# Expert layers' second part: the routing matrix loaded for three expert tiles at once

## The edit

The routing matrix in DRAM gets one more row i (129 in place of 128), so that three tiles can be read from e = 126 on. `wt` becomes two places of three tiles in place of three of two, the same size in SBUF. A load reads three tiles (runs of 3 x 64 floats, 768 bytes) in place of two (512 bytes), and there are 43 of them in each layer in place of 64. It is issued by `load_gates`, behind the loads of v and gl, and once the product of tile e (e = 1, 4, 7, ...) is done it loads tiles e + 5 to e + 7; before, the load for tiles e + 6 and e + 7 was issued between those of v and gl when the product of tile e (e even) was done. The added row is filled by one more small store for each of the six half tiles.

```diff
+WT = 3
-        wt, gl = late("wt", [P, NU // 2, 2 * DT, 2, P // 2]), late("gl", [P, NU, SD])
+        wt, gl = late("wt", [P, NU // WT, 2 * DT, WT, P // 2]), late("gl", [P, NU, SD])
...
-        wt_loaded = [sem(f"wt{q}_loaded") for q in range(NU // 2)]
+        wt_loaded = [sem(f"wt{q}_loaded") for q in range(NU // WT)]
...
+                    if n == 0:
+                        sp.dma_start(w_dram[t, half, :, P], wb[:, half, 0]).then_inc(w_stored[half], 16)
+
+                def load_gates(q, e):
+                    n = q % NU // WT
+                    sp.dma_start(wt[:, n].rearrange("p b i t -> p b (i t)"),
+                                 w_dram[:, :, :, bass.ds(e, WT)].rearrange("b h j i t -> j (b h) (i t)")).then_inc(wt_loaded[n], 16)
...
                     sp.dma_start(vr[:, q], v_tab[bass.ds(e * P, P), :]).then_inc(v_loaded[q], 16)
-                    if q % 2 == 0:
-                        sp.dma_start(wt[:, q // 2].rearrange("p b i t -> p b (i t)"),
-                                     w_dram[:, :, :, bass.ds(e, 2)].rearrange("b h j i t -> j (b h) (i t)")).then_inc(wt_loaded[q // 2], 16)
                     sp.dma_start(gl[:, q], gelu_dram[bass.ds(e, 1)].rearrange("a j t -> (a j) t")).then_inc(gl_loaded[q], 16)
...
                     load_v(q, e + NU)
+                    if q % WT == 1:
+                        load_gates(q - 1, e + (NU - 1))
...
-                            sp.wait_ge(w_stored[half], 16 * PIECES * DT)
+                            sp.wait_ge(w_stored[half], 16 * (PIECES + 1) * DT)
...
                     if e >= ET - NU:
                         load_v(e - (ET - NU), e - (ET - NU))
+                        if (e - (ET - NU)) % WT == 0:
+                            load_gates(e - (ET - NU), e - (ET - NU))
...
-                        act.wait_ge(w_stored[hh % 2], 16 * PIECES * (hh // 2))
+                        act.wait_ge(w_stored[hh % 2], 16 * (PIECES + 1) * (hh // 2))
...
-                    dve.wait_ge(wt_loaded[e % NU // 2], 16 * (e // NU + 1))
+                    dve.wait_ge(wt_loaded[e % NU // WT], 16 * (e // NU + 1))
...
-                    v.tensor_tensor(parts(pf[e % NH]), parts(gl[:, e % NU]), wt[:, e % NU // 2, :, e % 2], ALU.mult).then_inc(pf_made, 1)
+                    v.tensor_tensor(parts(pf[e % NH]), parts(gl[:, e % NU]), wt[:, e % NU // WT, :, e % WT], ALU.mult).then_inc(pf_made, 1)
...
-    w_dram = dram("routing", [TT - 1, 2, P, P, P // 2])
+    w_dram = dram("routing", [TT - 1, 2, P, P + 1, P // 2])
```

## The computation

```python
def peer_ffn(h, w_q, keys, u_tab, v_tab):          # v_tab: 16384 experts x 1024
    s = einsum(h @ w_q, keys)                      # 8 heads, two halves of 128 keys
    s_top, i_top = lax.top_k(s, 16)                # in each half
    best, pos = lax.top_k(cand, 16)                # of the 256 sums
    idx = i_a * 128 + i_b                          # 128 experts for each token
    gate = softmax(best)
    act = gelu(einsum('thkd,td->thk', take(u_tab, idx), h))
    return einsum('thkd,thk->td', take(v_tab, idx), gate * act)
```

## Baseline

| | |
|---|---|
| time, median of 3 runs | 3309.3 us (3306.87 to 3312.51) |
| span of the profiled execution | 3305.3 us |
| TensorE (PE) busy | 3189.0 us, 96% |
| TensorE weight loads (PEld) busy | 2745.2 us, 83% |
| VectorE (DVE) busy | 2607.8 us, 79% |
| GpSimd (POOL) busy | 2052.8 us, 62% |
| ScalarE (ACT) busy | 1161.1 us, 35% |
| moved by DMA | 856.31 MB in 364075 packets, mean 259 GB/s |

### Its profile

How to read it: one execution, slowest core, us unless ns; L and a number is a source line. 1 busy time by engine, 2 the same in 40 slices (tenths; PEclk the granted TensorE clock), 3 DMA queues, 4 the chain that set the end, 5 groups by cost and what they waited for, 6 DMA issues and landing times. The chain is left out here.

```text
span 3305.3 us, 57051 instructions
## 1 busy us (share of the span) xinstructions
PE 3189.0 (96%) x21428; PEld 2745.2 (83%) x21428; DVE 2607.8 (79%) x4810; ACT 1161.1 (35%) x1786; POOL 2052.8 (62%) x1304
## 2 busy tenths in 40 slices
PE   8998998899999999999999898999999999999998
PEld 3445887699999999888888777999999998888886
DVE  8583664589998886689899765899988866888997
ACT  0113544233334443333333423333344333333333
POOL 1122444377785655788888603777855568888884
PEclk9999998999999999999999999999999999999999
DMA  9750002377787887999999623777878889999995
GB/s 336 279 207 29 3 4 98 121 255 262 256 280 240 308 323 290 378 348 344 360 352 342 215 83 129 255 265 255 277 249 306 317 296 377 346 347 361 349 342 179
DMA packets 364075, 856.31 MB, mean 259 GB/s; under 512 B 32969, under 2 KB 201393, under 8 KB 355538
## 3 DMA queue, kind: packets, MB, share of 16 engines
q1 hardware_dynamic: 278610, 542.98, 47.3%
q0 software_dynamic: 85248, 310.42, 26.2%
HBM read 750.46 MB, written 102.81 MB: 258 GB/s over the span
## 5 line engine op out<-in xcount | busy, mean ns | idle before, releaser
L1804 PE MATMUL peer_acc<-peer_hhi,peer_uhi 128*128 128x384 f32 x2048 | 697.1, 340 | 8.4 <-POOL peer1same_ulo L2004 4.5
L1804 PE MATMUL peer_acc<-peer_hlo,peer_uhi 128*128 128x384 f32 x2048 | 686.2, 335 | 0.0
L2004 POOL TENSOR_TENSOR peer1same_ulo<-peer_u,peer_uhi 128x1024 fp32r<-128x1024 f32 x128 | 311.7, 2438 | 192.1 <-ACT peer_uhi L1884 190.7
L2004 POOL TENSOR_TENSOR peer0same_ulo<-peer_u,peer_uhi 128x1024 fp32r<-128x1024 f32 x128 | 311.7, 2438 | 191.9 <-ACT peer_uhi L1884 191.1
L1880 ACT ACTIVATE peer_gel<-peer_acc 128x384 f32<-128x384 f32 x256 | 125.7, 491 | 768.9 <-PE peer_acc L1804 768.9
L1804 PEld LDWEIGHTS peer_acc<-peer_hhi,peer_uhi 128*128 128x128 f32 x2048 | 386.3, 189 | 11.4 <-POOL peer1same_ulo L2004 5.8
L1804 PEld LDWEIGHTS peer_acc<-peer_hlo,peer_uhi 128*128 128x128 f32 x2048 | 386.2, 189 | 1.0 <-issue 0.5
L2035 POOL TENSOR_TENSOR peer0lsame_vlo<-peer0l_v,peer0l_vhi 128x1024 fp32r<-128x1024 f32 x128 | 310.3, 2424 | 85.6 <-ACT peer0l_vhi L1919 85.2
L2035 POOL TENSOR_TENSOR peer1lsame_vlo<-peer1l_v,peer1l_vhi 128x1024 fp32r<-128x1024 f32 x128 | 310.2, 2424 | 85.4 <-ACT peer1l_vhi L1919 84.7
L2067 DVE SCALAR_TENSOR_TENSOR peer_acc<-peer_row,peer_p_g,peer_acc 128x1024 f32<-128x1024 f32 x254 | 325.1, 1280 | 36.1 <-DMA peer_row<-in_pe_v,peer_idx 36.1
L1804 PE MATMUL peer_acc<-peer_hhi,peer0same_ulo 128*128 128x384 f32 x1024 | 343.7, 336 | 0.0
(11 more groups left out here) (453 smaller groups left out, 6892.7 us busy)
## 6 DMA issues: line engine op xcount, KB each, us to landing
peer_u<-in_pe_uT SPq DMA_DIRECT2D x256, 512.0 KB, 5.8
peer0l_v<-in_pe_v SPq DMA_DIRECT2D x128, 512.0 KB, 6.0
peer1l_v<-in_pe_v SPq DMA_DIRECT2D x128, 512.0 KB, 6.1
activations<-peer_gel SPq DMA_DIRECT2D x256, 192.0 KB, 6.1
rw_g<-in_ada POOLq DMA_DIRECT2D x60, 512.0 KB, 5.4
routing<-peer0m_wb SPq DMA_DIRECT2D x24, 1024.0 KB, 8.3
peer0l_wt<-routing SPq DMA_DIRECT2D x64, 384.0 KB, 7.5
peer0l_gl<-activations SPq DMA_DIRECT2D x128, 192.0 KB, 7.1
```

Source lines behind the costliest of these rows:

```text
L1804: mm = pe.matmul(ub[e % 2][:, 0:SD], a, h[:, k, 0:SD], start=(n == 0), stop=(n == 3 * KT - 1))
L2004: g.tensor_tensor(ulo[:, q].rearrange("p k e -> p (k e)"), u[:, q].rearrange("p k e -> p (k e)"), uhi[:, e % NH].bitcast(F32).rearrange("p ...
```

## Forecast, written ahead of the run

The prediction took TensorE to bound the second part, so the cheaper load wins nothing, and 84 refills at an average of 0.03 us add 2 to 3 us. That gave 3312 us, with a range from 3303 to 3345.

## Measured

About level: a run takes 0.45% more time than it did.

The kernel after takes 3323.9 us (median of four runs, 3321.0 to 3325.4) against 3308.1 us before (four runs, 3306.4 to 3312.5). The ratio is 1.0045 with a 95% interval of 1.0033 to 1.0057: slower by about 15 us. The profiled execution has a span of 3319.2 us, 13.9 us more than the one before.

What follows compares the result with a forecast made beforehand.

Steps and rivals of the forecast that it cites:

- likeliest case: Whole kernel: within 0.2% of the time before, chance 0.48; slower by over 0.2% 0.40, faster by over 0.2% 0.12.
- TensorE bounds the part, and a cheaper load can't shorten it: Second part: TensorE busy 100 of 100 us with 443 matmuls, so a cheaper routing load can't shorten it.
- The lost lead: Routing load in the second part: one tile of lead lost, 4.07 us, and about 0.5 us behind gl.
- The margin of a refill: Each refill: VectorE's remainder ready 2.9 to 4.4 us after product e - 3, wanted after 4.07; margin 1.2 to -0.3 us.
- What a late refill costs in all: Second part: a few late groups stall TensorE; 84 refills at an average of 0.03 us make 2 to 3 us.
- The place in the queue: Routing load issued behind the gl load: about 0.5 us of lead taken away.
- The strong way to a slower kernel: Second part: landings stretch to 10 us, about 0.7 us lost at each of 84 refills, 59 us, hence 3368 us.
- The range: Whole kernel: 3303 to 3345 us around the predicted 3312 us.

## Afterwards

### Why the prediction was right in its range and wrong in its likeliest case

Some names first. A product is TensorE's 18 matmuls for one tile e of experts. A refill is one load of the routing matrix for several tiles, and "late" means that its trigger, the end of a product, comes one product later. VectorE then multiplies it with the activations (`weigh`) and, in order, makes the remainder `plo` of the tile before, without which TensorE can't start that tile's product. The margin is the time by which `plo` is ready before TensorE wants it.

Main cause: the routing load lost its lead. In the change it is issued one product (4.1 us) later and behind the loads of v and of the activations (gl), where before it stood between them, so it lands just when VectorE wants it, and TensorE stops wherever the queue or VectorE is busier than usual. With the same three-tile loads issued early again the kernel took 3310.4 us, against 3308.6 us before and 3323.9 us with the change.

- **TensorE bounds the part, and a cheaper load can't shorten it: right.** Where nothing disturbs it TensorE does 443 matmuls in 100 us before and after. A third fewer routing loads, with longer runs and 31200 packets less (364075 to 332875), gave nothing: with the old lead and the large loads the ratio to before was 1.0003 (0.9994 to 1.0012).
- **The lost lead is what may cost time: right.** It costs without any three-tile load. With the old two-tile loads issued as late as in the change the kernel took 3330.2 us, 21.6 us more than before.
- **The margin of a refill: right.** For a refill whose first tile is e, I had put the landing 8.7 to 10.2 us after the end of product e - 5, and the margin of `plo` of the tile before it at 1.2 to -0.3 us. I had counted 0.6 us for `weigh`, where the row that I named shows 0.88; that changed little, since its median in the trace is 0.55. In the trace `weigh` of the first tile of three starts 8.7 us after it in layer 0 and 8.5 us in layer 1 (medians), and `plo` of the tile before is ready 0.8 and 0.7 us before TensorE wants it; before the change both it and its neighbours were ready 3.5 us ahead.
- **What a late refill costs in all: wrong, and that is the step that failed.** I had taken 84 refills at 0.03 us, 2 to 3 us, and the 0.03 us had no working behind it. It was 14.0 us in the profiled execution, clock included, 0.17 us for a refill, and not an average at all. That a few late refills would stop TensorE was right; which ones, and for how long, was missing. A margin of 0.7 us holds in the even run and breaks where something regular is in the way: before product 68, where 1.5 MB of norm rows stand in the queue and the landing takes 11.3 us in place of 7.2 (2.85 and 3.29 us of TensorE's time), and before products 121 and 125, where VectorE has norm work to do between `weigh` and `plo` (3.7 us in the two layers together). Both were in the code of before and took no time from TensorE there, with a margin of 3.5 us. I counted typical refills and didn't look for the disturbed ones.
- **The clock at the start: not foreseen.** TensorE waited 1.9 and 2.2 us in the two layers before the first matmul of the part, against 1.5 us before. Then eight matmuls came 0.43 us apart in place of 0.23, and the granted clock of that stretch is 0.91 where before it was 1.00: the lower of the two levels, 1.2 GHz, for a while. That is 1.55 us in each layer, 3.1 of the 14 us. The same happened in layer 1 of the kernel with the early three-tile loads, after a wait of 2.9 us, so it is part of the loss in this profile and is not shown to come from the lead.
- **The place in the queue: no run shows my price.** I had given 0.5 us for the move behind gl, and that move was not measured by itself. Issuing the routing load ahead of both v and gl (704 KB), at the same late trigger, brought the kernel to 3311.6 us, 12.3 us less than the change, and moved the start of `weigh` from 8.7 to 6.6 us after the end of product e - 5 (medians of layer 0): about 1.0 us by the earlier issue and 1.2 us by the shorter landing. That `weigh` now starts early enough is nearly the whole repair; the later trigger, with the load in front, costs 3 us or less.
- **The strong way to a slower kernel, 0.7 us at each of 84 refills once landings reach 10 us, didn't happen:** the median landing was 7.2 us and most refills cost nothing. Its price was also too low by my own steps: a landing of 10 us makes `plo` ready 5.5 us after product e - 3, 1.4 us late and not 0.7.
- **The range.** The measured time, 3323.9 us, lies in the range of 3303 to 3345 us, but outside the 0.2% in which I had put the likeliest case. The upper end of the range was not worked out from any step, so that the time lies in it is partly luck.

Open: how much of the last 2 to 3 us between the kernels with the lead given back or the load put in front, and the one before, is real. The interval of the early three-tile loads holds 1, that of the routing load issued first begins at 1.0000.

### What to carry to other kernels

When a prefetch is moved or merged, work out its margin as the time from landing to the last moment the bound engine can bear, through every in-order engine in between, and then look for the places that are not typical: a bulk load in the same queue, a block of other work on the in-order engine, the first and the last turn. Here a margin of 0.7 us behind a landing of 7 us held in the even run and failed exactly there. If buffers force a load to be issued late, put it ahead of the loads that have slack: here that alone gave back 12 of 15 us.

### What the hardware showed that I had not expected

VectorE got work done faster when it was made to wait. `plo`, VectorE's remainder of the routing product, is a subtraction of 128x384 elements. It takes 0.55 us by itself and took 2.0 us on average before, when 114 of the 128 in layer 0 ran beside `vlo` (2.4 us), GpSimd's remainder of v; and VectorE's busy time was 2607.8 us. After the change, with other moments for the same instructions, a third of them took 0.64 us, as the lines by form show (busy us, mean ns):

```profile
L2174 DVE TENSOR_TENSOR peer0l_plo<-kept_g_row,peer0l_phi 128x384 fp32r<-128x384 f32 x43 | 77.9, 1813 | 2.9 <-ACT peer0l_phi L1934 2.8
L2174 DVE TENSOR_TENSOR peer0l_plo<-kept_gate,peer0l_phi 128x384 fp32r<-128x384 f32 x43 | 65.5, 1523 | 0.0
L2174 DVE TENSOR_TENSOR peer0l_plo<-kept_b_row,peer0l_phi 128x384 fp32r<-128x384 f32 x42 | 26.9, 640 | 0.0
```

VectorE's busy time fell to 2527.9 us with the same 4810 instructions, and GpSimd's `vlo` rose from 2424 to 2545 ns. The Trainium skill ("SBUF — State Buffer", section on who interferes with whom) says that a VectorE instruction with two inputs in SBUF contends with a GpSimd instruction that reads SBUF; the durations here, 0.55 us alone and up to 3.3 us where it overlaps `vlo`, agree. So a busy VectorE (91% of a stretch before, 78% after) was partly a waiting one, and it had more room for a late refill than its busy share told.

TensorE's clock didn't fall at one length of idle time. At the start of a second part it stayed at 1.00 after waits of 1.5 and 1.75 us and fell after 1.9, 2.2 and 2.9 us. After waits of 2.06 us it fell with the two-tile loads issued late, and it stayed up with the norm rows loaded one by one. In the middle of a part it stayed at 1.00 after the waits of 2.7 and 3.1 us that the change made before product 68, and it fell after the one of 4.1 us with the late two-tile loads. The stretch around the 2.7 us in the kernel after (columns as in the stretches above: busy us of PE, PEld, DVE, ACT and POOL, then the granted clock, the DMA share and GB/s):

```profile
1640.00:1660.00 20.00, 17.30 (x77) 14.04 (x76) 16.04 (x15) 6.99 (x10) 15.20 (x9) 1.00 0.97 343
```
